# Row steps of the small triangular systems moved from VectorE to GpSimd in a hybrid encoder block

## The chip, the cores and the metric

The kernel runs on one core of one Trainium2 chip. The metric is the device time of one execution in microseconds, lower is better; the time of a kernel is the median of its runs. The engines are TensorE (PE; its weight loads are PEld), VectorE (DVE), ScalarE (ACT), GpSimd (POOL) and SyncE (SP), which issues most of the DMAs here.

## The reference

One layer of an encoder on 16 learned tokens and 1024 real ones, width 1024, float32: an input LayerNorm, a projection to the inputs of two mixers (neighbourhood attention and a bidirectional gated DeltaNet with 8 heads of 128), their gated sum, a LayerNorm, a mixture of 32 experts (top 1 group, top 2 experts in it), and a last LayerNorm. The part that matters is the chunked delta rule, for each head and both directions:

```python
m = jnp.where(strict, jnp.einsum('bhnid,bhnjd->bhnij', kb, k) * decay, 0.0)
rhs = jnp.concatenate([v * beta[..., None], kb * jnp.exp(gc)[..., None]], axis=-1)
sol = lax.linalg.triangular_solve(jnp.eye(C, dtype=q.dtype) + m, rhs, left_side=True,
                                  lower=True, unit_diagonal=True)
```

The kernel does not solve with a right side: it makes the inverse of the unit triangular matrix, first of its small diagonal blocks of 16 tokens, then level by level (16 to 32, 64, 128 tokens) with matmuls.

## The kernel before

The function `deltanet` handles the 8 heads in a software pipeline. It runs 11 rounds (`ROUNDS = GH + 3`) of 24 ticks (`TICKS`). In round i the engines work on up to four heads at once: head i is projected, convolved over 5 taps and normalised (stage a), head i-1 gets its decays, its Gram matrices and its inverse (stage b), head i-2 runs the scan over 8 tiles of 128 tokens, three ticks for each tile (stage c), and head i-3 is gated and stored (stage f). Each engine has one queue, and each queue's order is written out by hand as a loop over rounds and ticks; a semaphore wait in the queue holds back all that stands behind it. Several engines may be in different ticks at one time.

Steady rounds, which have stages a, b and c, are rounds 2 to 7. Round 1 has no scan, round 8 has no projection of q, k and v.

Stage b of head h goes like this. At ticks 1 and 2 VectorE weighs the Gram matrices (`weighed`, L1550). SP sends the 64 diagonal blocks of 16 x 16 to DRAM (`send_blocks`, tick 3) and fetches them back (`fetch_blocks`, tick 4) so that a partition holds one system: 64 systems of the forward direction and the same 64, turned, for the backward one. From tick 6 on:

- GpSimd has filled the unit matrix `solved` (`unit_of`, tick 5, L1729 and L1731).
- VectorE scales the blocks by beta (`system_of`, tick 6, L1559 for the forward half and L1560 for the backward half, which it also reverses).
- The row steps (`solve_rows`) are 15 pairs of small dependent instructions: an outer product of column j of the system and row j of the solution (L1572), subtracted from the rows below (L1576). Pair j works on (15-j) x (j+1) elements of each partition: 15, 28, 39, 48, 55, 60, 63, 64, 63, 60, 55, 48, 39, 28, 15, in all 680 and, with both instructions of a pair, 1360. Each waits for the semaphore `solve` that the one before it counted up. They go in four portions, at ticks 6, 7, 8 (four pairs each) and 9 (three pairs).
- VectorE turns the backward half back (`turn_back`, tick 9, L1581 and L1583).
- SP sends the solved blocks to DRAM (`send_solved`, tick 10, L978 and L979), and after these have landed it fetches them back in their places with eight DMAs (`fetch_solved`, tick 11, L985). Behind them in SP's queue stand the next head weights (L945) and decay tiles (L958) of the scan.
- VectorE spreads them over 128 x 128 tiles (`spread_blocks`, tick 13, L1588 first, then L1591, L1597 and, by `sides`, L1603), and GpSimd masks the turned ones (`sides_t`, tick 14, L1740).
- TensorE starts the first level with them (`level_x`, tick 14, L1143).

What else stands in the queues around ticks 6 to 12 of a steady round:

- VectorE: the taps of the convolution (`convolve`, L1470 for the first and L1473 for four more, ticks 6 to 8), `silu_of` (L1478, tick 9), `normed` (L1482, tick 11), three operations of the 16 learned tokens (`meta_level`, L1518 to L1522, ticks 6 and 10), and the scan: `with_beta` (L1628, two instructions at ticks 7, 10, ...), the residual (L1640, ticks 6, 9, 12) and the state (L1651, ticks 8, 11), for which TensorE's next step of the scan waits (L1171, at ticks 9, 12). Within a tick the scan comes first, the convolution next, stage b last.
- ScalarE: the tanh (L1290) between the last tap and `silu_of`, the square (L1294) behind it, for which TensorE's sums of squares wait (L1069, tick 10).
- GpSimd: `a_sides` (L1757, two instructions at ticks 0, 3, 6, ...), `queries` (L1749, two instructions at ticks 1, 4, 7, ...; each waits for a decay tile from ScalarE, L1386), `level` (L1723), and two small copies (L1787, tick 12). It has no work of stage b at ticks 6 to 9.

Of the kernel before, what the change touches and what calls it, by code (L numbers as in the profile page):

```python
# [18 lines left out]
ALU = mybir.AluOpType  # L19
# [3 lines left out]
P = 128  # L23
# [25 lines left out]
EDGE = 2 ** BASE  # L49
# [757 lines left out]
def deltanet(nc, io, keep):  # L807
# [10 lines left out]
    with ExitStack() as ctx:  # L818
# [47 lines left out]
        square = lambda a: a.rearrange("p (j i) -> p j i", i=EDGE)  # L866
# [590 lines left out]
        def _(v):  # L1457
# [93 lines left out]
                    ins.then_inc(done, 1)  # L1551

            def system_of(h):
                step = lambda n: v.wait_ge(solve, SOLVE * h + n)
                v.wait_ge(blocks_in, 32 * (h + 1))
                beta = keep["beta_block"][:, h, :]
                every = lambda a: a.unsqueeze(1).to_broadcast([64, EDGE, EDGE])

                v.tensor_tensor(square(system[0:64, :]), square(blocks[0:64, :]), every(beta[0:64, :]), ALU.mult).then_inc(solve, 1)  # L1559
                v.tensor_tensor(square(system[64:P, :]), square(blocks[64:P, ::-1]), every(beta[64:P, ::-1]), ALU.mult).then_inc(solve, 1)  # L1560
                step(2)


            def solve_rows(h, lo, hi):
                for j in range(lo, hi):
                    n = EDGE - 1 - j
                    step = lambda m: v.wait_ge(solve, SOLVE * h + m)
                    if j == 0:
                        v.wait_ge(unit, 2 * h + 2)
                    part = update[:, 0:n * (j + 1)].rearrange("p (i c) -> p i c", c=j + 1)  # L1570
                    step(2 + 2 * j)
                    v.tensor_tensor(part, square(system)[:, j, j + 1:EDGE].unsqueeze(2).to_broadcast([P, n, j + 1]),  # L1572
                                    square(solved)[:, j, 0:j + 1].unsqueeze(1).to_broadcast([P, n, j + 1]), ALU.mult).then_inc(solve, 1)
                    step(3 + 2 * j)
                    below = square(solved)[:, j + 1:EDGE, 0:j + 1]
                    v.tensor_tensor(below, below, part, ALU.subtract).then_inc(solve, 1)  # L1576

            def turn_back(h):
                v.wait_ge(solve, SOLVE * h + 2 * EDGE)

                v.memset(solved[64:P, 0:EE:EDGE + 1], 0.0).then_inc(solve, 1)  # L1581
                v.wait_ge(solve, SOLVE * h + 2 * EDGE + 1)
                v.tensor_copy(system[64:P, :], solved[64:P, ::-1]).then_inc(solve, 1)  # L1583
# [92 lines left out]
            for i in range(ROUNDS):  # L1676
                a, b, c, f = i < GH, 0 <= i - 1 < GH, 0 <= i - 2 < GH, 0 <= i - 3 < GH
                for t in range(TICKS):
                    if c:
                        scan(i - 2, t // 3, t % 3)  # L1680
                    if f and t == 3:
                        finish(i)
                    if b and t == 2:
                        meta_start(i - 1)
                    if b and t in (6, 10, 14):
                        meta_level(i - 1, (t - 2) // 4)
                    if a and t in (6, 7, 8, 12, 13, 14, 18, 19, 20):
                        convolve(i, t // 6 - 1, ((0, 1), (2, 3), (4,))[t % 6])
                    if a and t in (9, 15, 21):
                        silu_of(i, t // 6 - 1)  # L1690
                    if a and t in (11, 17):
                        normed(i, t // 6 - 1)
                    if c and t == 23:
                        gate(i)
                    if b:
                        k, at_level = level_of(t)
                        if t == 0:
                            args(i - 1, 0)
                            args(i - 1, 1)
                        elif t in (1, 2):  # L1700
                            weighed(i - 1, t - 1)
                        elif 6 <= t < 10:
                            if t == 6:
                                system_of(i - 1)
                            solve_rows(i - 1, 4 * (t - 6), min(4 * (t - 6) + 4, EDGE - 1))
                            if t == 9:
                                turn_back(i - 1)
                        elif t == 13:
                            spread_blocks(i - 1)
                        elif k and at_level:  # L1710
                            level_up(i - 1, k, at_level - 1)

        @block.gpsimd
        def _(g):
# [10 lines left out]
            def unit_of(h):  # L1725

                if h:
                    g.wait_ge(xs, 6 * h)
                g.memset(solved, 0.0).then_inc(unit, 1)  # L1729
                g.wait_ge(unit, 2 * h + 1)  # L1730
                g.memset(solved[:, 0:EE:EDGE + 1], 1.0).then_inc(unit, 1)  # L1731

            def sides_t(h, k, bt):
                bs = batch(bt)
# [25 lines left out]
            for i in range(ROUNDS):  # L1760
                a, b, c = i < GH, 0 <= i - 1 < GH, 0 <= i - 2 < GH
                for t in range(TICKS):
                    if c and t % 3 == 0:
                        a_sides(TT * (i - 2) + t // 3)
                    if c and t % 3 == 1 and TT * (i - 2) + t // 3 + 1 < TT * GH:
                        queries(TT * (i - 2) + t // 3 + 1)
                    if i == 1 and t == 22:
                        queries(0)
                    if b:
                        h = i - 1  # L1770
                        k, at_level = level_of(t)
                        if t in (3, 4):
                            level(h, BASE, t - 3)
                        elif t == 5:
                            unit_of(h)
                        elif k and at_level == 0:
                            sides_t(h, k, 0)
                            sides_t(h, k, 1)
                        elif k and k < LAST:
                            level(h, k + 1, at_level - 1)  # L1780
                    if a and t == 12:
                        g.wait_ge(kq_in, 2 * i + 1)
                        if i:

                            g.wait_ge(a_read, copied("meta", i, 0))
                        for at_col in (0, 32):
                            ins = g.tensor_copy(mkv[:, 0, at_col:at_col + META], kq[:, i % 3, 0, 0:META])  # L1787
                        ins.then_inc(mkv_in, 1)
                    if a and t == 22:
                        g.wait_ge(silu, 3 * i + 3)  # L1790
                        for at_col in (0, 32):
                            ins = g.tensor_copy(mkv[:, 1, at_col:at_col + META], vv[:, i % 2, 0:META])
                        ins.then_inc(mkv_in, 1)
# [1027 lines left out]
```

## Time and profile before

| | |
|---|---|
| Runs | 2375.13, 2373.36, 2366.94 us |
| Median | 2373.36 us |
| Profiled execution, its own time | 2369.12 us |
| Span of the profiled execution | 2367.3 us |
| Granted TensorE clock, mean | 0.968 |
| Stage of `deltanet`, rounds with row steps (heads 0 to 7) | about 440 us to 1300 us of the span |

The profiled execution was 2369.12 us long, 1.8 us more than its span, and 4.2 us below the median of the three runs. The profile's page gives the busy time of each engine over the whole span; the trace behind it gives each instruction with its start and duration, what its engine waited for before it, and the same sums for any stretch. Times of the trace are counted from the start of the span. The name of a tile is that of a large buffer (arena) for nearly all operands of this stage, so that lines tell the instructions apart, not names.

### The profile page before, as it was taken

How to read it: one execution, taken by the hardware profiler on the slowest of the kernel's cores; microseconds unless marked ns; L12 is line 12 of the kernel's file. 1: busy time of each engine (PE TensorE's matmuls, PEld its weight loads, DVE VectorE, ACT ScalarE, POOL GpSimd, SP SyncE). 2: the span in 40 equal slices, each digit the busy share in tenths (PEclk: the TensorE clock that was granted, in tenths of full speed). 3: DMA queues.
4: the chain of work that ended last, by engine and by line, in shares of the span. 5: the costliest groups of instructions: out<-in, count | busy, mean ns of one | idle time of the engine just before them, and what ended most of it. 6: DMA issues, size and time to landing. Idle time of an engine off the chain costs nothing. (4 is left out here: it accounts for less than half of the span.)

```text
span 2367.3 us, 24479 instructions
## 1 busy us (share of the span) xinstructions
PE 2175.3 (92%) x8320; PEld 1303.0 (55%) x8320; DVE 1026.5 (43%) x2286; ACT 641.8 (27%) x1569; POOL 588.6 (25%) x721
## 2 busy tenths in 40 slices
PE   5999998878999998989888799999999889999987
PEld 3566665556666666666665544444444544444433
DVE  5444444466667676676765311012123512111116
ACT  3333332333444444544442310000000011111110
POOL 7203400022424242434333201030113112321110
PEclk9999998998999999999999899999999989999999
DMA  7302101111121202020211225220225158888835
GB/s 254 86 4 60 37 27 41 48 29 40 35 62 33 64 26 64 25 64 26 63 47 49 70 102 194 87 91 14 70 90 196 80 207 326 336 321 311 321 130 217
DMA packets 130687, 257.09 MB, mean 109 GB/s; under 512 B 70992, under 2 KB 92816, under 8 KB 116992
## 3 DMA queue, kind: packets, MB, share of 16 engines
q1 hardware_dynamic: 114032, 235.48, 29.1%
q0 software_dynamic: 16528, 20.00, 2.7%
q8 instruction: 70, 1.15, 0.2%
q14 instruction: 57, 0.47, 0.1%
HBM read 236.36 MB, written 37.92 MB: 116 GB/s over the span
## 5 line engine op out<-in xcount | busy, mean ns | idle before, releaser
L1058 PE MATMUL gdn_bank<-hT,w_head 128*128 128x347 f32 (+2 forms) x1408 | 483.4, 489 | 11.5 <-ACT arena L1273 5.0
L1058 PEld LDWEIGHTS gdn_bank<-hT,w_head 128*128 128x128 f32 x1408 | 260.0, 193 | 165.0 <-issue 59.1
L2463 PE MATMUL tail_bank<-arena 128*128 128x512 f32 x544 | 244.1, 603 | 2.2 <-DVE arena L2189 1.2
L2303 PE MATMUL tail_bank<-hT,arena 128*128 128x512 f32 x448 | 194.6, 592 | 0.0
L449 PE MATMUL front_bank<-hT,arena 128*128 128x347 f32 (+5 forms) x512 | 179.2, 496 | 0.0
L2463 PEld LDWEIGHTS tail_bank<-arena 128*128 128x128 f32 x544 | 102.6, 194 | 120.0 <-issue 120.0
L1749 POOL TENSOR_TENSOR arena<-arena 128x128 f32<-128x128 f32 x128 | 76.6, 619 | 294.2 <-ACT arena L1386 259.1
L2303 PEld LDWEIGHTS tail_bank<-hT,arena 128*128 128x128 f32 x448 | 85.0, 190 | 105.1 <-issue 104.8
L307 POOL DMA_DIRECT2D arena<-in_bias x192 | 101.9, 540 | 149.5 <-DVE arena L689 147.5
L1473 DVE SCALAR_TENSOR_TENSOR arena<-arena,colv 128x1040 f32<-128x1040 f32 x96 | 129.9, 1353 | 1.9
L449 PEld LDWEIGHTS front_bank<-hT,arena 128*128 128x128 f32 x512 | 95.0, 194 | 56.8 <-issue 26.3
L2481 PE MATMUL tail_bank<-arena 128*128 128x512 f32 x272 | 122.5, 593 | 1.6 <-ACT arena L2583 1.6
L2038 DVE SCALAR_TENSOR_TENSOR arena<-arena,tail_bank 128x512 f32<-128x512 f32 x32 | 20.6, 683 | 235.9 <-PE tail_bank L2322 227.5
L2195 DVE SCALAR_TENSOR_TENSOR arena<-arena,tail_bank 128x256 f32<-128x256 f32 x34 | 14.3, 421 | 233.0 <-ACT arena L2577 233.0
L1740 POOL TENSOR_TENSOR arena<-arena,con 128x512 f32<-128x512 f32 x48 | 79.5, 1662 | 139.8 <-DVE arena L1597 59.5
L2322 PE MATMUL tail_bank<-arena 128*128 128x512 f32 x256 | 112.5, 592 | 0.0
L2346 PE MATMUL tail_bank<-arena 128*128 128x512 f32 x256 | 111.1, 593 | 0.0
L2665 POOL DMA_INDIRECT s_y<-arena,tail_y_index x32 | 31.8, 993 | 282.8 <-DVE arena L2203 276.1
L1757 POOL TENSOR_TENSOR arena<-arena,con 128x128 f32<-128x128 f32 x128 | 93.6, 750 | 0.0
L2540 ACT ACTIVATE arena<-tail_bank 128x512 f32<-128x512 f32 x28 | 15.2, 594 | 272.4 <-PE tail_bank L2303 272.4
L2322 PEld LDWEIGHTS tail_bank<-arena 128*128 128x128 f32 x256 | 48.7, 190 | 61.1 <-issue 61.1
L2346 PEld LDWEIGHTS tail_bank<-arena 128*128 128x128 f32 x256 | 48.4, 190 | 58.7 <-issue 58.7
(349 smaller groups left out, 3480.6 us busy)
## 6 DMA issues: line engine op xcount, KB each, us to landing
arena<-in_w_gate_up SPq DMA_DIRECT2D x34, 2048.0 KB, 8.6
arena<-in_w_down SPq DMA_DIRECT2D x34, 1024.0 KB, 11.9
w_head<-in_w_gdn SPq DMA_DIRECT2D x32, 512.0 KB, 4.1
arena<-in_w_merge SPq DMA_DIRECT2D x16, 1024.0 KB, 5.1
arena<-in_w_merge SPq DMA_DIRECT2D x16, 768.0 KB, 4.3
arena<-s_rows SPq DMA_DIRECT2D x8, 1024.0 KB, 6.7
arena<-s_rows SPq DMA_DIRECT2D x128, 64.0 KB, 3.5
arena<-s_y SPq DMA_DIRECT2D x8, 1024.0 KB, 11.9
```

What stands on the lines that cost most here:

```text
L307: eng.dma_start(dst, src).then_inc(bias_in[half][p % 2], 16)
L449: ins = pe.matmul(bank[6 + e % 2][:, 0:n], w[:, p % 2, c, m, :], hT[:, c, a:a + n], start=(c == 0), stop=(c == DC - 1))
L1058: ins = pe.matmul(abank(n)[:, 0:hi - lo], w[:, ld % 2, c, :], hT[:, c, lo:hi], start=(c == 0), stop=(c == DC - 1))
L1473: v.scalar_tensor_tensor(dst, src[:, j:j + L], taps[:, j:j + 1], dst, ALU.mult, ALU.add).then_inc(conv, 1)
L1740: g.tensor_tensor(et[:, bs, :], ft[:, h % 2, bs, :], four(side(k)), ALU.mult).then_inc(et_d, 1)
L1749: g.tensor_tensor(qd[:, n % 2, d, :], kq[:, h % 3, 1, tok(tile_of(d, s))], rt[:, n % 3, d, :], ALU.mult).then_inc(qd_d, 1)
L1757: g.tensor_tensor(at[:, n % 2, d, :], atc[:, h % 2, tile_of(d, s), :], incl[:, d, :], ALU.mult).then_inc(at_d, 1)
L2303: ins = pe.matmul(bank[q][:, :], w_gate[:, DC * q + c, :], hT[:, c, META + HALF * k:META + HALF * k + HALF], start=(c == 0), stop=(c == DC ...
L2322: ins = pe.matmul(bank[b + 1][:, :], w[:, NPAIR + c, :], og[k][:, c, :], start=(c == 0), stop=(c == GH - 1))
L2346: ins = pe.matmul(bank[MIX[t][f]][:, :], merged[k][:, c, P * (t % 4):P * (t % 4) + P], wo[:, c, HALF * f:HALF * f + HALF], start=(c == 0), ...
L2463: ins = pe.matmul(bank[2 + b % 2][:, :], xT[:, b % 2, c, :], w_up[b % RING][:, c, :], start=(c == 0), stop=(c == DC - 1))
L2481: ins = pe.matmul(bank[5 + f2][:, :], hidT[:, b % 2, f, :], w_dn[b % RING][:, f, HALF * f2:HALF * f2 + HALF], start=(f == 0), stop=(f == F ...
```

## The change

The row steps, all 30 instructions of each head, are issued by GpSimd instead of VectorE, with the same operands, at the same ticks 6 to 9 of GpSimd's own queue, behind `a_sides` (ticks 6 and 9) and `queries` (tick 7). VectorE keeps the scaling (tick 6) and the turn (now at tick 10, behind that tick's scan and `meta_level`). The wait of VectorE on its own two scaling instructions falls away, since GpSimd's first row step waits for the same count. The counts of the semaphore `solve` are as before.

```diff
             def system_of(h):
-                step = lambda n: v.wait_ge(solve, SOLVE * h + n)
                 v.wait_ge(blocks_in, 32 * (h + 1))
...
-                step(2)
-            def solve_rows(h, lo, hi):
...
-                    v.tensor_tensor(part, square(system)[:, j, j + 1:EDGE].unsqueeze(2).to_broadcast([P, n, j + 1]),
-                                    square(solved)[:, j, 0:j + 1].unsqueeze(1).to_broadcast([P, n, j + 1]), ALU.mult).then_inc(solve, 1)
...
-                    v.tensor_tensor(below, below, part, ALU.subtract).then_inc(solve, 1)
...
-                        elif 6 <= t < 10:
-                            if t == 6:
-                                system_of(i - 1)
-                            solve_rows(i - 1, 4 * (t - 6), min(4 * (t - 6) + 4, EDGE - 1))
-                            if t == 9:
-                                turn_back(i - 1)
+                        elif t == 6:
+                            system_of(i - 1)
+                        elif t == 10:
+                            turn_back(i - 1)
...
+            def solve_rows(h, lo, hi):
+                for j in range(lo, hi):
+                    n = EDGE - 1 - j
+                    step = lambda m: g.wait_ge(solve, SOLVE * h + m)
+                    if j == 0:
+                        g.wait_ge(unit, 2 * h + 2)
+                    part = update[:, 0:n * (j + 1)].rearrange("p (i c) -> p i c", c=j + 1)
+                    step(2 + 2 * j)
+                    g.tensor_tensor(part, square(system)[:, j, j + 1:EDGE].unsqueeze(2).to_broadcast([P, n, j + 1]),
+                                    square(solved)[:, j, 0:j + 1].unsqueeze(1).to_broadcast([P, n, j + 1]), ALU.mult).then_inc(solve, 1)
+                    step(3 + 2 * j)
+                    below = square(solved)[:, j + 1:EDGE, 0:j + 1]
+                    g.tensor_tensor(below, below, part, ALU.subtract).then_inc(solve, 1)
...
                         elif t == 5:
                             unit_of(h)
+                        elif 6 <= t < 10:
+                            solve_rows(h, 4 * (t - 6), min(4 * (t - 6) + 4, EDGE - 1))
```

## Rows read from the trace of the kernel before

**Rows 1.** Windows of one steady round each: busy us (count) by engine, granted clock.
```profile
592.00:704.00 112.00, 104.12 (x522) 74.17 (x521) 77.22 (x170) 50.75 (x118) 41.14 (x50) 1.00 0.16 47
704.00:815.00 111.00, 103.07 (x507) 72.93 (x506) 77.17 (x169) 49.24 (x118) 41.15 (x50) 0.98 0.17 47
```

**Rows 2.** Waits of TensorE, 704 to 815 us: in total, times, longest.
```profile
PE gdn_bank L1171 <- DVE arena L1651: 2.3, 1, 2.3
PE gdn_bank L1069 <- ACT arena L1294: 1.4, 1, 1.4
...
PE gdn_bank L1157 <- ACT arena L1381: 0.8, 1, 0.8
PE gdn_bank L1177 <- DVE arena L1640: 0.8, 1, 0.8
```

**Rows 3.** Timeline of VectorE, head 2: start, us, instruction, count, idle before.
```profile
685.04 0.42 DVE L1560 TENSOR_TENSOR arena<-arena,tabx 64x256 f32<-64x256 f32 x1
...
687.83 2.63 DVE L1473 SCALAR_TENSOR_TENSOR arena<-arena,colv 128x1040 f32<-128x1040 f32 x2
...
692.30 0.60 DVE L1651 SCALAR_TENSOR_TENSOR arena<-arena,tab,gdn_bank 128x128 f32<-128x128 f32 x2
...
699.65 0.29 DVE L1583 COPY arena<-arena 64x256 f32<-64x256 f32 x1
...
713.48 0.28 DVE L1588 TENSOR_TENSOR arena<-arena 128x128 f32<-128x128 f32 x1
```

**Rows 4.** Groups of VectorE, 460 to 1290 us: busy us, mean ns, idle before.
```profile
L1572 DVE TENSOR_TENSOR arena<-arena 128x15 f32<-128x15 f32 (+7 forms) x120 | 26.3, 219 | 4.1
L1576 DVE TENSOR_TENSOR arena<-arena 128x15 f32<-128x15 f32 (+7 forms) x120 | 26.0, 216 | 4.1
```

**Rows 5.** Lines L1757 and L1723 of GpSimd: duration ns min/median/max.
```profile
L1757 POOL TENSOR_TENSOR arena<-arena,con x128: 444/458/1482, 540.1 to 1352.3; 128x128 f32<-128x128 f32 x128
...
L1723 POOL TENSOR_TENSOR arena<-arena,con x48: 1257/1268/2266, 456.3 to 1285.9; 128x512 f32<-128x512 f32 x48
```

**Rows 6.** Groups of GpSimd from 1378 us on (L2632 waits for L2630 before it).
```profile
L2632 POOL TENSOR_TENSOR hT<-hT,arena 128x1024 f32<-128x1024 f32 x8 | 19.2, 2396 | 0.6
```

**Rows 7.** Timeline of GpSimd and VectorE where they meet, head 2.
```profile
696.59 1.42 DVE L1478 SCALAR_TENSOR_TENSOR arena<-arena 128x1040 f32<-128x1040 f32 x1
...
696.86 1.45 POOL L1757 TENSOR_TENSOR arena<-arena,con 128x128 f32<-128x128 f32 x1
...
697.93 0.45 DVE L1572 TENSOR_TENSOR arena<-arena 128x39 f32<-128x39 f32 x1
```

**Rows 8.** Timeline of TensorE, heads 2 and 7: scan step at tick 12, first level.
```profile
707.01 0.61 PE L1171 MATMUL gdn_bank<-arena 128*128 128x128 f32 x4
...
717.15 1.09 PE L1143 MATMUL gdn_bank<-arena 128*128 128x128 f32 x8
...
1270.43 1.13 PE L1143 MATMUL gdn_bank<-arena 128*128 128x128 f32 x8 [2.23 <-issue]
```

**Rows 9.** Timeline of VectorE: systems and spreading of heads 0, 3 and 7.
```profile
473.39 0.42 DVE L1560 TENSOR_TENSOR arena<-arena,tabx 64x256 f32<-64x256 f32 x1
...
499.79 0.28 DVE L1588 TENSOR_TENSOR arena<-arena 128x128 f32<-128x128 f32 x1
...
796.68 0.42 DVE L1560 TENSOR_TENSOR arena<-arena,tabx 64x256 f32<-64x256 f32 x1
...
826.80 0.28 DVE L1588 TENSOR_TENSOR arena<-arena 128x128 f32<-128x128 f32 x1
...
1247.43 0.42 DVE L1560 TENSOR_TENSOR arena<-arena,tabx 64x256 f32<-64x256 f32 x1
...
1257.15 0.29 DVE L1583 COPY arena<-arena 64x256 f32<-64x256 f32 x1
...
1266.80 0.29 DVE L1588 TENSOR_TENSOR arena<-arena 128x128 f32<-128x128 f32 x1 [3.36 <-DMA arena<-s_y]
```

**Rows 10.** Windows behind ticks 9 and 10 of heads 2, 3, 5: the clock stands third from the end.
```profile
699.00:703.00 4.00, 3.84 (x13) 2.57 (x14) 1.85 (x10) 3.95 (x10) 0.00 (x0) 1.00 0.16 37
811.00:815.00 4.00, 4.00 (x9) 2.38 (x9) 1.55 (x8) 3.48 (x9) 0.00 (x0) 0.57 0.14 33
...
1036.00:1040.00 4.00, 2.68 (x9) 1.81 (x10) 2.90 (x14) 3.77 (x8) 0.47 (x1) 1.00 0.10 25
```

More of the change, by code:

```diff
@@ L1560, in system_of @@
                 v.tensor_tensor(square(system[64:P, :]), square(blocks[64:P, ::-1]), every(beta[64:P, ::-1]), ALU.mult).then_inc(solve, 1)
-                step(2)
-            def solve_rows(h, lo, hi):
[L1565 to L1571, printed above, removed]
-                    v.tensor_tensor(part, square(system)[:, j, j + 1:EDGE].unsqueeze(2).to_broadcast([P, n, j + 1]),
-                                    square(solved)[:, j, 0:j + 1].unsqueeze(1).to_broadcast([P, n, j + 1]), ALU.mult).then_inc(solve, 1)
-                    step(3 + 2 * j)
-                    below = square(solved)[:, j + 1:EDGE, 0:j + 1]
-                    v.tensor_tensor(below, below, part, ALU.subtract).then_inc(solve, 1)
             def turn_back(h):
```

## The prediction

> **What bounds the kernel now.** I read the windows of whole rounds first. In a steady round TensorE is busy for 104.1 of 112 us and 103.1 of 111 us, VectorE for 77 us, GpSimd for 41 us [rows 1]. TensorE sets the pace, and only its idle time, some 8 us in a round, can be won. So the next view is TensorE's waits in one round. Three of them lie at ticks 9 and 10: 2.3 us for the scan's state from VectorE (L1651), 0.8 us for the residual (L1640), 1.4 us for the square behind the silu (L1294): 4.5 us of the 8 [rows 2]. The timeline of VectorE says why: between the end of `system_of` at 685.46 us and the end of `turn_back` at 699.94 us it works through the 30 row steps with taps, scan steps and silu between them, and the state comes at 692.30 us [rows 3]. The row steps take 52.3 us for eight heads, 6.5 us for a head, at 0.218 us each [rows 4]. That is what is moved off a queue for which TensorE waits.
>
> The other thing to see is the chain of stage b, since its end is also on TensorE's path: row steps, turn, DMA out, DMA back, spreading (L1588), first level (L1143). In the last head VectorE stands idle for it: turn's end at 1257.44 us, L1588 at 1266.80 us after 3.36 us idle for the DMA [rows 9]. So turn to spreading costs 9.4 us and no less. L1143 follows 3.6 us behind L1588, with TensorE idle 2.2 us [rows 8, 9]. In head 2, L1588 starts at 713.48 us, 13.5 us behind the turn, so 4.1 us of slack; the lag to L1143 is 3.7 us there too [rows 3, 8].
>
> **What is removed.** VectorE loses 6.5 us of row steps a head. In head 2 its three taps, the scan pieces and the silu come up without them, the state is there when TensorE has finished its projections, and the three waits of 4.5 us fall to about nothing. That is the ceiling: 4.5 us in each of seven rounds, some 31 us, if the chain on GpSimd keeps up. (Round 1 has no scan, but its square comes as much earlier.)
>
> **What is added on GpSimd, one step.** No row shows GpSimd with so few elements. A TENSOR_TENSOR of 128 elements takes 0.444 us undisturbed, one of 512 takes 1.257 us [rows 5]: 2.12 ns for an element and 0.173 us fixed. The 1360 elements of a head over 30 steps are 45.3 each: 0.269 us. Each waits for the one before; a dependent pair on GpSimd leaves 0.6 us idle in 8, 0.075 us each [rows 6]. So a step is 0.344 us, a head 10.3 us. Bounds: not below 0.173 + 0.075 = 0.25 us a step; above, the flat price of the nearest row, 0.444 + 0.075 = 0.519 us. I take the line, since it is drawn by two sizes of the same operation, but the end at 0.52 is open, because the many short strided rows of the operands have no counterpart.
>
> **Beside VectorE.** The rows where the two engines meet: while VectorE runs L1478 of 1.42 us, a GpSimd TENSOR_TENSOR of 128 elements lasts 1.45 us instead of 0.44, and ends 0.31 us behind it; the small L1572 behind that lasts 0.45 us instead of 0.22 [rows 4, 5, 7]. So a row step that meets a long VectorE operation loses 1.0 us, and the one queued next on VectorE loses one step's data part, 0.1 to 0.25 us. The page "SBUF — State Buffer" of the Trainium skill, section "Who interferes with whom", says that VectorE with two SBUF inputs and GpSimd exclude each other for a whole instruction; the trace agrees, with the 1.45 us.
>
> In the steady round four such long ones fall into the chain (L1473 three times, L1478 once): 4.0 us. Four L1628 of 0.3 us cost about 0.2 each, with the meta operations 0.7. On GpSimd's own queue the chain is also behind two `queries` and two `a_sides`, 4 x 0.44 = 1.7 us; both are ready by then (before, they ran at 681 to 684 us). Sum for a steady head: 10.3 + 4.0 + 0.7 + 1.7 = 16.7 us, and 0.5 us for the turn: 17.2 us, against 14.5 us now [rows 3]. VectorE itself is pushed by about 1 us in all, inside the idle time it has gained.
>
> **The sum for a head.** What counts is the distance from the end of `system_of` to L1588. It needs 17.2 + 9.4 = 26.6 us. Head 2 has 713.48 - 685.46 = 28.0 us [rows 3]: gain 1.5 us, not 4.5, for L1588 would now wait for the DMA by 3 us, and TensorE with it at tick 14. Heads 1 and 5 are like head 2. In heads 3, 4 and 6 the distance is 29.7 us (head 3: 797.10 to 826.80 us [rows 9]; the others 29.4 and 29.7), since the granted clock fell for some us at ticks 10 and 11 (0.57 in head 3, against 1.00 in heads 2 and 5 [rows 10]). There the gain is 3.1 us if such a fall is still covered by the wait, 1.5 us if it comes in the open at tick 14, where the idle time is now; I take 2.3. Steady heads: 3 x 1.5 + 3 x 2.3 = 11.4 us.
>
> Head 0 (no scan, so no `queries` or `a_sides`): 10.3 + 4.0 + 0.5 + 9.4 = 24.2 us against 499.79 - 473.81 = 26.0 us [rows 9]: gain 1.8 us. Head 7 (no taps, no silu) is already waiting for this chain: 10.3 + 0.7 + 1.7 + 0.5 + 9.4 = 22.6 us against 1266.80 - 1247.85 = 18.95 us [rows 9]: loss 3.6 us. Total: 11.4 + 1.8 - 3.6 = 9.6 us gained. The profiled execution would go from 2369.1 to 2359.5 us; its time lies 4.2 us below the median of the runs, so for the median: 2373.4 - 9.6 = 2363.8 us.
>
> **Where VectorE now stands in a wait.** `turn_back` at tick 10 waits for GpSimd, and behind it on VectorE are the state of tick 11 (L1651) and `normed` (L1482). TensorE wants that state for L1171 of tick 12, at 707.01 us before [rows 8], at 702.5 us with all 4.5 us won. The turn would end at 685.46 + 17.2 = 702.7 us, the state at about 703.2 us: 0.7 us of stall, inside the 3 us that tick 14 gives back anyway. SP's queue stands in `send_solved` some 3 us longer; behind it are head weights and decay tiles that are used several ticks later. GpSimd's `queries` of tick 10 moves from 696 to 703 us and is wanted at tick 14. These three I cost at nothing; if the chain were 5 us longer, the first would cost as much as tick 14.
>
> **Rivals.**
>
> 1. *The flat price (slower).* A row step on GpSimd costs what 128 elements cost, 0.519 us with its wait. For it: no row shows less than 0.444 us for the operation. Against it: the straight line through 128 and 512. The place is the same chain; the excess 0.175 us x 240 steps = 42 us is paid in full, since every head waits at tick 14: 2363.8 + 42 = 2406 us. It decides from 9.6 / 240 = 0.04 us a step on. The Trainium skill's page "GPSIMD Engine Reference", section "Engine selection", bears on it: elementwise work on GpSimd takes about twice VectorE's time. Twice 0.218 us, with the wait of 0.075, is 0.511 us, 2404 us, by an estimate from rows 4 under that rule; the rows of 128 elements agree with it, the line does not.
> 2. *The waits only change places (same).* A step costs 0.36 to 0.41 us, or the granted clock falls at tick 14 in each round. For it: the gain rests on 1.5 us in a chain of 26.6, and a fall costs about 1.7 us (29.7 less 28.0). Then 2366 to 2380 us; centre 2373.
> 3. *The whole ceiling (faster by much).* GpSimd slips its steps into VectorE's gaps and loses nothing to it: 4.7 us less a steady head. Then all 4.5 us of seven rounds are won and head 7 loses 2.9: 2373.4 - 28.6 = 2345 us. Against it: the 1.45 us row.
>
> **How the numbers follow.** A change within 0.3% (7 us) is about what a measurement of this kernel cannot tell from none. Chances: forecast 0.42, with a range of its own of 2354 to 2366 us; rival 1 0.26 (2380 to 2406); rival 2 0.27; rival 3 0.05. So faster 0.47, same 0.27, slower 0.26. The range of 2351 to 2399 us leaves out rival 3 and the far end of rival 1, some 0.15 together.
>
> **What the profile after would show.** GpSimd's row steps at 0.2 to 0.31 us undisturbed and up to 1.4 us beside L1473; VectorE's L1651 of tick 8 no more a wait of TensorE; turn's end about 17 us behind `system_of` in steady heads and 13 in head 7; L1588 released by the DMA in each round; TensorE idle some 2 to 3 us before L1143. The prediction is wrong if an undisturbed step costs 0.44 us or more, if a step loses much more or less than 1 us to a long VectorE operation, or if TensorE waits at tick 12 as well.

## The result and the profile after

The changed kernel takes 2344.74 us (median of four runs, 2343.88 to 2346.76) against 2370.15 us for the kernel before (four runs, 2365.98 to 2375.13): ratio 0.9889, 95% interval 0.9874 to 0.9905. That is 1.1% faster. The forecast was faster by 0.4%, and 2344.74 us lies below its range. The profiled execution took 2343.88 us with a span of 2342.1 us, 25.2 us less than the profiled one of before.

The head of the page after: GpSimd has 240 instructions more, VectorE 240 fewer.

```profile
span 2342.1 us, 24479 instructions
...
PE 2170.9 (93%) x8320; PEld 1302.0 (56%) x8320; DVE 977.7 (42%) x2046; ACT 639.7 (27%) x1569; POOL 670.6 (29%) x961
```

Windows of the kernel after, for [rows 1 and 10]: two steady rounds, then the stretch of all steady rounds, then the stretch behind head 7 (busy us and count by engine; the granted clock is third from the end).

```profile
597.00:704.00 107.00, 102.81 (x513) 73.23 (x512) 70.07 (x140) 50.24 (x117) 50.80 (x81) 1.00 0.17 50
704.00:811.00 107.00, 102.75 (x515) 73.75 (x516) 69.99 (x138) 50.24 (x117) 50.85 (x80) 1.00 0.17 49
545.00:1190.00 645.00, 616.81 (x3089) 441.37 (x3087) 420.14 (x829) 295.55 (x695) 306.91 (x480) 1.00 0.17 50
1240.00:1344.00 104.00, 84.97 (x406) 63.67 (x407) 41.79 (x102) 32.10 (x90) 34.91 (x52) 0.84 0.16 52
```

A steady round, from one first level (L1143) to the next, is down from 111.6 us (113.3 us where the granted clock fell on the way) to 107.7 us. In the windows above TensorE is busy for 102.8 of 107 us; VectorE gave up 7 us, GpSimd took on 9.7 us. Between 545 and 1190 us the granted clock stays at 1.00, its 2.4 GHz level, where before it fell to half, 1.2 GHz, four times, for 3.4 us each, behind the waits of ticks 9 and 10.

Waits of TensorE in the kernel after, 704 to 811 us, for [rows 2] (total, times, longest):

```profile
PE gdn_bank L1090 <- ACT arena L1336: 0.9, 1, 0.9
PE gdn_bank L1157 <- ACT arena L1381: 0.8, 1, 0.8
PE gdn_bank L1069 <- ACT arena L1294: 0.8, 1, 0.8
PE gdn_bank L1076 <- ACT arena L1294: 0.7, 1, 0.7
PE gdn_bank L1143 <- issue: 0.6, 1, 0.6
```

The 2.3 us for the state (L1171) and the 0.8 us for the residual (L1177) are gone, and the 1.4 us of L1069 is 0.8 us. The wait of 3 us at L1143 that the prediction put in their place isn't there.

Timeline of VectorE in the kernel after, head 2, for [rows 3]. The lines have moved: system_of ends with L1559, turn_back is L1564 and L1566, the spreading starts with L1571, the state is L1634.

```profile
675.34 0.42 DVE L1559 TENSOR_TENSOR arena<-arena,tabx 64x256 f32<-64x256 f32 x1
...
691.78 0.07 DVE L1564 MEMSET arena<- 64x16 f32 x1 [4.39 <-POOL arena L1727]
691.89 0.39 DVE L1566 COPY arena<-arena 64x256 f32<-64x256 f32 x1
692.31 0.60 DVE L1634 SCALAR_TENSOR_TENSOR arena<-arena,tab,gdn_bank 128x128 f32<-128x128 f32 x2
...
697.59 2.62 DVE L1473 SCALAR_TENSOR_TENSOR arena<-arena,colv 128x1040 f32<-128x1040 f32 x2
700.40 0.29 DVE L1571 TENSOR_TENSOR arena<-arena 128x128 f32<-128x128 f32 x1 [0.19 <-DMA arena<-s_y]
```

VectorE stands 4.39 us for the last row step and loses nothing by it. The system ends at 675.76 us, the turn at 692.28 us, and L1571 starts at 700.40 us: 16.5 us for the chain, 8.1 us from turn to spreading, 24.6 us in all. The landing comes 0.19 us after VectorE is done with its taps (L1473), which stand ahead of the spreading in any case. TensorE follows, in its own timeline:

```profile
693.66 0.61 PE L1171 MATMUL gdn_bank<-arena 128*128 128x128 f32 x4
...
704.04 1.13 PE L1143 MATMUL gdn_bank<-arena 128*128 128x128 f32 x8
...
811.76 0.91 PE L1143 MATMUL gdn_bank<-arena 128*128 128x128 f32 x6
```

The row steps on GpSimd, same head (30 instructions from 675.90 to 691.71 us; the ones shown are the first six, a pair of the largest, and the last):

```profile
675.90 0.31 POOL L1723 TENSOR_TENSOR arena<-arena 128x15 f32<-128x15 f32 x1 [9.70 <-DVE arena L1559]
676.29 0.23 POOL L1727 TENSOR_TENSOR arena<-arena 128x15 f32<-128x15 f32 x1
676.60 1.11 POOL L1723 TENSOR_TENSOR arena<-arena 128x28 f32<-128x28 f32 x1
677.79 1.27 POOL L1727 TENSOR_TENSOR arena<-arena 128x28 f32<-128x28 f32 x1
679.14 0.25 POOL L1723 TENSOR_TENSOR arena<-arena 128x39 f32<-128x39 f32 x1
679.47 1.34 POOL L1727 TENSOR_TENSOR arena<-arena 128x39 f32<-128x39 f32 x1
...
685.49 0.29 POOL L1723 TENSOR_TENSOR arena<-arena 128x64 f32<-128x64 f32 x1
685.86 0.32 POOL L1727 TENSOR_TENSOR arena<-arena 128x64 f32<-128x64 f32 x1
...
691.49 0.22 POOL L1727 TENSOR_TENSOR arena<-arena 128x15 f32<-128x15 f32 x1
```

A step takes 0.21 to 0.32 us where nothing is in its way, and 0.3 to 0.4 us from one start to the next. Four of the 30 meet a long operation of VectorE and take 1.11 to 1.34 us.

**Where the 25.2 us are.** I follow the start of L1143, head by head. Head 0 has it at 498.83 us, 4.6 us earlier; 2.0 us of that was there before its system_of, ahead of the change (in the kernels below that system ends anywhere between 469.8 and 475.4 us, so this part is scatter), and 2.6 us is the distance from system to spreading (26.0 to 23.3 us). The six steady heads take 637.3 us (498.83 to 1136.12) instead of 665.2: 27.9 us. Head 7 gives back 1.9 us (101.8 to 103.7). Behind head 7, 3.7 us are lost up to the last scan matmul of TensorE (103.8 us against 100.1, at a granted clock of 0.84 against 0.88), and 1.7 us in the rest of the program. 4.6 + 27.9 - 1.9 - 3.7 - 1.7 = 25.2. The 3.7 us need not come from the moved row steps: experiment 1, which has them on VectorE, takes the same 103.8 us at 0.84 there. What makes this stretch longer or shorter stays open; over all the kernels below it takes 100.5 to 106.4 us, at clocks of 0.90 to 0.78. The question is why the steady heads gave 27.9 us and not 11.4.

### The profile page after: what moved, and what is told of

It reads as the page before. It is cut to its first block and busy times, and to the rows that moved or that the text cites. A ratio compares the mean times of both kernels' runs of the same rounds, so it can differ in the third digit from the quotient of the medians.

```text
span 2342.1 us, 24479 instructions
## 1 busy us (share of the span) xinstructions
PE 2170.9 (93%) x8320; PEld 1302.0 (56%) x8320; DVE 977.7 (42%) x2046; ACT 639.7 (27%) x1569; POOL 670.6 (29%) x961
## 5 line engine op out<-in xcount | busy, mean ns | idle before, releaser
L1473 DVE SCALAR_TENSOR_TENSOR arena<-arena,colv 128x1040 f32<-128x1040 f32 x96 | 129.4, 1348 | 2.0
L1753 POOL TENSOR_TENSOR arena<-arena,con 128x128 f32<-128x128 f32 x128 | 83.6, 672 | 0.0
```

Source lines behind the costliest of these rows:

```text
L1473: v.scalar_tensor_tensor(dst, src[:, j:j + L], taps[:, j:j + 1], dst, ALU.mult, ALU.add).then_inc(conv, 1)
L1753: g.tensor_tensor(at[:, n % 2, d, :], atc[:, h % 2, tile_of(d, s), :], incl[:, d, :], ALU.mult).then_inc(at_d, 1)
```

## Experiments

The ratios are against the kernel before. Three sets of kernels shared a chip and its runs of the kernel before: the first four (before 2371.03 us), the next four (2372.76), the last four (2371.63). An edit that adds lines shifts those behind it, so the same instruction can have another line number than in the changed kernel.

**1. The new tick of the turn alone.** The kernel before, with turn_back at tick 10:

```diff
-                            if t == 9:
-                                turn_back(i - 1)
+                        elif t == 10:
+                            turn_back(i - 1)
```

> The kernel before with one thing of the change: turn_back at tick 10 instead of 9, the row steps still on VectorE. Theory Q (the gain is VectorE's queue freed of the row steps: TensorE's waits for the state, the residual and the square at ticks 9 and 10, 3.7 us a steady head, and with them the falls of the granted clock): no change, 2366 to 2374 us. Rival P (the place of the turn matters: scan and meta operations of tick 10 go ahead of it): some of the 26 us is here, 2350 to 2365 us.

Measured: 2372.44 us, ratio 1.0002 (0.9992 to 1.0012). The turn ends 15.6 us behind the system instead of 14.5, and the spreading stays 28.0 us behind it; TensorE's waits at ticks 9 and 10 are those of [rows 2]. So the new tick of the turn gives nothing, and the gain is in the row steps. (In head 7 alone the turn comes 2.5 us later, and that round is 103.0 us instead of 101.8; the time does not show it.) One more thing shows in head 7: turn to spreading is 8.12 us here, with the same DMAs and VectorE idle, where [rows 9] had 9.4 us:

```profile
1257.93 0.29 DVE L1583 COPY arena<-arena 64x256 f32<-64x256 f32 x1
...
1266.34 0.29 DVE L1588 TENSOR_TENSOR arena<-arena 128x128 f32<-128x128 f32 x1 [4.60 <-DMA arena<-s_y]
```

**2. No row steps at all.** What is left out is the row steps, so the unit matrix is turned and sent in place of each inverse, and the output is a different one. `system_of` counts `solve` up for the missing steps, so that the waits behind it are met. What remains shows how far any placing of the row steps can go.

```diff
-                v.tensor_tensor(square(system[64:P, :]), square(blocks[64:P, ::-1]), every(beta[64:P, ::-1]), ALU.mult).then_inc(solve, 1)
+                v.tensor_tensor(square(system[64:P, :]), square(blocks[64:P, ::-1]), every(beta[64:P, ::-1]), ALU.mult).then_inc(solve, 1 + 2 * (EDGE - 1))
...
-                        elif 6 <= t < 10:
-                            solve_rows(h, 4 * (t - 6), min(4 * (t - 6) + 4, EDGE - 1))
```

> The changed kernel with the 30 row steps of each head left out (the inverse of the small blocks is the unit matrix, so the output differs). Ceiling of what any faster chain could give. Theory Q: VectorE's queue is as in the changed kernel, so a steady round stays at 107 to 107.7 us between first levels; only head 7 and a little of heads 0 and 5 gain: 2330 to 2341 us. Rival C (the chain on GpSimd and the DMAs still holds back each steady round by 2 us or more): steady rounds of 105 us or less, 2310 to 2328 us.

Measured: 2343.47 us, ratio 0.9878 (0.9861 to 0.9894). A timeline of its TensorE has L1143 at

```profile
703.29 0.91 PE L1143 MATMUL gdn_bank<-arena 128*128 128x128 f32 x6
...
810.75 0.96 PE L1143 MATMUL gdn_bank<-arena 128*128 128x128 f32 x7
```

107.4 us apart, 0.3 us less than with all the steps on GpSimd. So in the steady rounds the change takes practically all that row steps can give. The time is 2.5 us above the upper end of what was expected, though the round of head 7 is 100.0 us instead of 103.7: behind it, up to the last scan matmul, this trace takes 106.3 us at a granted clock of 0.78, 2.5 us more than the changed kernel.

**3 and 4. More steps in the chain.** Four and twelve dependent multiplications of 44 elements, ahead of pair 12 (their result is not used):

```diff
+                    if j == 12:
+                        again = update[:, 0:44]
+                        for k in range(4):
+                            g.wait_ge(more, 4 * h + k)
+                            g.tensor_tensor(again, again, again, ALU.mult).then_inc(more, 1)
+                        g.wait_ge(more, 4 * h + 4)
```

> The changed kernel with 4 more dependent GpSimd operations of 44 elements in each head's chain (multiplications of a scratch stretch, output unchanged), about 0.35 us each, 1.4 us a head. It puts back in every head about what the prediction had the DMA round trip too long by. Theory Q with the finding that DMA landing and VectorE's taps end within 0.2 us of each other: the delay is paid in full, 8 x 1.3 = 10 us, so 2354 to 2358 us, steady rounds of 109 us. Rival S (slack as in the kernel before, where L1588 came 4 us behind the landing): 2344 to 2348 us.

> As the last one with 12 more steps, 4.2 us a head. Theory Q: paid in full, 8 x 4.1 = 33 us, 2374 to 2382 us, steady rounds of 111.8 us, and falls of the granted clock may come back (1.7 us each). Rival S: 2345 to 2350 us.

Measured: with four, 2356.39 us, ratio 0.9936 (0.992 to 0.9953); with twelve, 2379.07 us, 1.0036 (1.0026 to 1.0045). Both lie in their expected ranges. Against 2344.74 us that is 11.7 us for 32 steps and 34.3 us for 96: 0.36 us a step both times, all of it in the time. The distance from system to spreading goes from 24.65 to 26.1 us in most steady heads with four, the round from 107.7 to 109.2 us. So the chain does sit on TensorE's path, with no slack; it is just shorter than I thought. The price of a dependent step can be read here too: system to turn grows by 1.4 us for four and 4.1 us for twelve, 0.36 and 0.34 us each, near the forecast 0.344. (These steps work on one contiguous stretch of 44 elements; those of the row steps themselves are below.) With twelve a second stall shows in the waits of TensorE, 590 to 760 us:

```profile
PE gdn_bank L1172 <- DVE arena L1635: 6.6, 2, 3.3
```

It is the scan step of tick 12 (L1171 in the changed kernel), which waits for the state of tick 11, which is queued on VectorE behind the turn and now arrives 3.3 us too late in each head. The falls of the clock are back.

**5 and 6. Half of the row steps on each engine.** First half on GpSimd (ticks 6 and 7) and second on VectorE (ticks 8 and 9), then the other way round. Both engines have a `solve_rows` here, and GpSimd's ticks are cut to its half; the lines on VectorE's order are:

```diff
-                        elif t == 10:
-                            turn_back(i - 1)
+                        elif t in (8, 9):
+                            solve_rows(i - 1, 4 * (t - 6), min(4 * (t - 6) + 4, EDGE - 1))
+                            if t == 9:
+                                turn_back(i - 1)
```

```diff
-                        elif t == 6:
-                            system_of(i - 1)
+                        elif t in (6, 7):
+                            if t == 6:
+                                system_of(i - 1)
+                            solve_rows(i - 1, 4 * (t - 6), 4 * (t - 6) + 4)
```

> The row steps of pairs 0 to 7 (ticks 6 and 7) on GpSimd, those of pairs 8 to 14 (ticks 8 and 9) on VectorE, turn at tick 9. Theory Q: VectorE comes to tick 8 at 679 us of the changed kernel's head 2 and then stands until GpSimd's pair 7 ends (686 us there), with the residual and the silu of tick 9 behind it; TensorE waits some 5 us at ticks 9 to 10, so a steady round is 111 to 114 us and the time 2368 to 2390 us, no gain or slower than before. Rival W (what counts is only how much work VectorE has): half of the gain, 2355 to 2360 us.

> Pairs 0 to 7 (ticks 6 and 7) on VectorE, pairs 8 to 14 (ticks 8 and 9) on GpSimd, turn at tick 10. Theory Q: the wait for the state at tick 9 (2.3 us) stays, those for the residual and the square shrink (0.8 and 0.6 of 1.4 us); steady rounds of 110.2 us without a fall of the clock, 2358 to 2364 us. Rival W: half of the gain too, 2355 to 2360 us, but with the wait at tick 9 halved as well.

Measured: 2391.41 us, ratio 1.0081 (1.0064 to 1.0098), and 2361.32 us, ratio 0.9957 (0.994 to 0.9974). The first is slower than before, with half of VectorE's steps gone, and 1.4 us above what was expected of it. TensorE's longest wait in it, 590 to 760 us:

```profile
PE gdn_bank L1177 <- DVE arena L1637: 4.6, 1, 4.6
```

VectorE's second half waits at tick 8 for GpSimd's first, with the scan's residual (L1637) queued behind:

```profile
698.00 0.46 DVE L1569 TENSOR_TENSOR arena<-arena 128x63 f32<-128x63 f32 x1 [4.58 <-POOL arena L1743]
```

The other order, inside its expected range, keeps 1.9 us of the wait for the state (L1171 <- L1648) and 1.1 us at L1069, and its rounds of 109.9 us lie between 111.6 and 107.7; in two of them the clock still fell, and they take 111.3 us. In these two kernels the handover decides, not the number of steps: on VectorE nothing that TensorE needs soon may stand behind a wait for GpSimd before tick 10.

**7. The way back in two DMAs.** The fetch of the solved blocks in two DMAs of 64 partitions instead of eight of 16:

```diff
-                back = solved_dram.rearrange("(e b i c) -> b i e c", b=TT, i=EDGE, c=EDGE)
-                for b in range(TT):
-                    sp.dma_start(blocks[EDGE * b:EDGE * b + EDGE, :].rearrange("p (e c) -> p e c", c=EDGE), back[b, :, :, :])\
+                back = solved_dram.rearrange("(e p c) -> p e c", p=P, c=EDGE)
+                for b in range(2):
+                    at = slice(P // 2 * b, P // 2 * (b + 1))
+                    sp.dma_start(blocks[at, :].rearrange("p (e c) -> p e c", c=EDGE), back[at, :, :])\
...
-                v.wait_ge(solved_in, 16 * TT * (h + 1))
+                v.wait_ge(solved_in, 16 * 2 * (h + 1))
```

> The changed kernel with the solved blocks fetched back by two DMAs of 64 partitions instead of eight of 16 (same bytes): five sixths of the 3.8 us of issue on SP fall away. If the two land in 2.2 to 3.5 us, the distance from turn to landing falls from 8.1 to 5.5 to 7 us. Theory Q: steady rounds are already at what VectorE's taps and TensorE allow (0.2 us of wait each), so only heads 0, 5 and 7 gain: 2339 to 2344 us. Rival C (the chain still costs in every head): 2325 to 2335 us.

Measured: 2338.95 us (2330.53 to 2340.72), ratio 0.9852 (0.9829 to 0.9875), at the lower edge of what was expected. Where nothing else holds the spreading (heads 0 and 7), turn to spreading falls from 8.1 to 6.2 us. In a steady head it falls only to 7.85 us, and there L1572 (the spreading) waits for nothing but VectorE's taps:

```profile
692.78 0.07 DVE L1565 MEMSET arena<- 64x16 f32 x1 [4.39 <-POOL arena L1728]
...
701.12 0.29 DVE L1572 TENSOR_TENSOR arena<-arena 128x128 f32<-128x128 f32 x1
```

The round is 107.4 us, that of the kernel without row steps. This is the ceiling reached from the other side: of the 1.9 us won on the DMA 0.3 us counts in a steady round, because the taps stand right behind.

**8. Two DMAs with twelve more steps.** Both edits together; by the chain alone, 1.9 us of the 12 x 0.36 = 4.3 us should have come back in each head.

> Both edits, 12 more steps and the fetch in two DMAs. Theory Q: what the shorter way back saves (about 2.6 us a head) is bought back in full now that the chain binds: 2379 - 8 x 2.6 = 2358 us (2354 to 2364). If the 12 steps cost by another way (GpSimd's own queue late for the scan), little is bought back: 2370 to 2380 us.

Measured: 2372.4 us, ratio 0.9999 (0.9986 to 1.0011): 14 us above the 2358 us that was expected, and inside the range of its alternative, though not by the way named there. Its VectorE, head 2, and the wait of TensorE, 704 to 818 us:

```profile
703.76 0.07 DVE L1566 MEMSET arena<- 64x16 f32 x1 [8.43 <-POOL arena L1735]
...
704.28 0.60 DVE L1636 SCALAR_TENSOR_TENSOR arena<-arena,tab,gdn_bank 128x128 f32<-128x128 f32 x2
...
712.04 0.28 DVE L1573 TENSOR_TENSOR arena<-arena 128x128 f32<-128x128 f32 x1
```

```profile
PE gdn_bank L1173 <- DVE arena L1636: 6.4, 2, 3.2
```

The wait for the state is 3.2 us, as it was with eight DMAs (3.3), and from the turn on VectorE has the same work of 7.8 us ahead of it up to the spreading, so a faster DMA buys little: from system to spreading heads 0 and 7 win 2.0 us each against experiment 4, but the six steady heads together take 660.1 us instead of 662.1, and the time is 6.7 us below. I had taken the DMA for the only gate at the end of the chain. There are two: the landing, and VectorE's queue behind the turn.

**9. The turn on GpSimd.** To free VectorE of its wait, turn_back, otherwise unchanged, is issued by GpSimd behind the last row step, and GpSimd then waits for the copy:

```diff
-                        elif t == 10:
-                            turn_back(i - 1)
...
+                g.tensor_copy(system[64:P, :], solved[64:P, ::-1]).then_inc(solve, 1)
+                g.wait_ge(solve, SOLVE * h + 2 * EDGE + 2)
...
                             solve_rows(h, 4 * (t - 6), min(4 * (t - 6) + 4, EDGE - 1))
+                            if t == 9:
+                                turn_back(h)
```

> The changed kernel with turn_back on GpSimd too, right behind the last row step, so that VectorE never waits for GpSimd at tick 10 (4.4 us in head 2 of the trace after). Theory G (two gates: the landing of the solved blocks, which comes 0.2 us late, and the state of tick 11 behind turn_back on VectorE, which comes 0.7 us early): without more delay in the chain the second gate is not shut, so nothing is won, and the turn may be a little slower on GpSimd: 2343 to 2350 us. Rival V (the wait of VectorE costs already): 2335 to 2341 us.

Measured: 2353.25 us, ratio 0.9917 (0.99 to 0.9935), 6.2 us slower than the changed kernel in the same set and 3.3 us above what was expected. System to turn grows by 1.0 us in a steady head, to 17.5 us, and its round from 107.7 to 108.7 us. The timeline of its GpSimd where the turn falls, then that of its VectorE:

```profile
697.00 0.12 POOL L1723 MEMSET arena<- 64x16 f32 x1
697.19 1.32 POOL L1725 COPY arena<-arena 64x256 f32<-64x256 f32 x1
```

```profile
697.01 1.24 DVE L1482 TENSOR_TENSOR arena<-arena 128x1040 f32<-128x1040 f32 x1 [0.55 <-ACT arena L1302]
```

The copy takes 1.32 us instead of 0.39 (on VectorE after, and on GpSimd undisturbed in the next experiment), and beside it VectorE, no longer waiting, has gone on to L1482. In the changed kernel VectorE's idle 4.39 us kept the end of GpSimd's chain clear.

**10. All three together.** Twelve more steps, two DMAs, the turn on GpSimd:

> 12 more steps, the fetch in two DMAs, and the turn on GpSimd. Theory G: with 12 more steps alone and with the short fetch, TensorE waited 3.2 us a head at tick 12 for the state behind turn_back; with the turn off VectorE that wait goes, and the chain is 20.0 + 0.7 + 5.5 = 26.2 us against the 24.4 that the taps need: 1.8 us in each of seven heads and 4.2 us in head 7 over the 2339 us of the short fetch, 2354 to 2362 us, and no wait of TensorE for the state at tick 12. If the 12 steps cost by something else on GpSimd's queue: 2368 to 2376 us as before.

Measured: 2393.58 us, ratio 1.0095 (1.0079 to 1.0112): 31.6 us above the upper end of what was expected. TensorE waits for the state no more, but now VectorE's taps of ticks 12 and 13 run beside the end of the chain, and system to turn takes 25.0 us where 20.7 were expected. GpSimd's timeline:

```profile
705.73 4.92 POOL L1720 TENSOR_TENSOR arena<-arena 128x44 f32<-128x44 f32 x12
710.73 0.78 POOL L1722 TENSOR_TENSOR arena<-arena 128x39 f32<-128x39 f32 x1
711.58 1.26 POOL L1726 TENSOR_TENSOR arena<-arena 128x39 f32<-128x39 f32 x1
...
713.55 1.09 POOL L1722 TENSOR_TENSOR arena<-arena 128x15 f32<-128x15 f32 x1
714.72 1.26 POOL L1726 TENSOR_TENSOR arena<-arena 128x15 f32<-128x15 f32 x1
```

TensorE then waits 2.4 us for `a_sides` (L1194 <- L1760), which is queued behind them, and 2.5 us at the first level (0.6 us in the changed kernel). The steady rounds take 114.35 us. Freed of one gate, the chain runs into a worse one.

**11. The changed kernel again**, beside the last set:

> The changed kernel itself, on the same chip as the others of this call: 2342 to 2348 us, 0.9889 of the kernel before. It also gives one more trace in which to see which heads have a late landing of the outgoing DMAs, and whether an instruction fetch is on the queues in those windows and in no others.

Measured: 2347.05 us (2344.74 to 2351.11), ratio 0.9905 (0.9888 to 0.9921). Rounds of 107.7 us as in the first trace, and 109.5 us for that of head 5 (109.0 there).

**12. The best of both.** Fetch in two DMAs; head 7, which has no taps to get out of the way, solved by VectorE as before. The lines on VectorE's order (`solve_rows` stands on both engines, and GpSimd's has `i < GH` added):

```diff
+                        elif 6 <= t < 10:
+                            if t == 6:
+                                system_of(i - 1)
+                            if i == GH:
+                                solve_rows(i - 1, 4 * (t - 6), min(4 * (t - 6) + 4, EDGE - 1))
+                                if t == 9:
+                                    turn_back(i - 1)
+                        elif t == 10 and i < GH:
+                            turn_back(i - 1)
```

> A candidate beyond the change: fetch in two DMAs, and head 7, which has no taps beside it, keeps its row steps and its turn on VectorE (ticks 6 to 9, as in the kernel before). Theory: its chain to the turn is 12.6 us on GpSimd and 9.6 us on VectorE, and head 7 waits for it in full: 3 us less than the short fetch alone, 2334 to 2338 us. If head 7's chain is not on the path that sets the end: 2338 to 2341 us.

Measured: 2334.16 us (2328.6 to 2337.12), ratio 0.9837 (0.982 to 0.9854). The steady rounds are 107.4 us, the round of head 7 is 99.1 us (103.7 in the changed kernel, 102.3 in experiment 7). It is the fastest version: 37.5 us ahead of the kernel before and 12.9 us ahead of the changed one in the same set.

## Why the prediction missed

**What bounds the kernel: right.** Head 2's three waits at ticks 9 and 10 were worth 3.7 us (2.3, 0.8 and 0.6 us of the 1.4), and another 0.5 us came ahead of system_of (below). Experiment 2 puts the ceiling at 4.2 us a round (111.6 less 107.4), against the forecast 4.5.

**A step's price: right.** 0.344 us forecast. In head 7 of the changed kernel, with no taps beside them, the 30 steps take 11.87 us with 1.66 us of `queries` and `a_sides` between them: 0.34 us each. Experiments 3 and 4 have 0.36 and 0.34 us. Undisturbed a step takes 0.21 to 0.32 us, as said. Rival 1's 0.519 us is out. The Trainium skill's "GPSIMD Engine Reference", section "Engine selection", would have a step at about twice VectorE's time. At these 15 to 64 elements the trace does not agree: it shows 0.27 us against 0.218 us [rows 4], about 1.25 times.

**Beside VectorE: right in number and price.** Four steps of head 2 met a long operation, 4.97 us in all for four that cost 0.27 us alone: 3.9 us against 4.0 forecast. The page "SBUF — State Buffer" of the Trainium skill, section "Who interferes with whom", says that of VectorE with two inputs in SBUF and GpSimd the one waits for the other's whole instruction. The trace agrees with it in each of the four, and in the copy of 1.32 us in experiment 9.

**The chain: 0.7 us too long.** 17.2 us forecast, 16.5 us measured in a steady head; in head 7 13.2 us forecast (10.3 + 0.7 + 1.7 + 0.5), 12.6 us measured. It is the term of 0.7 us for the small scan and meta operations: the 26 steps of head 2 that met no long operation average 0.275 us, those of head 7 0.273. Over six steady heads: 4.1 us.

**Turn to spreading, "9.4 us and no less": the step that failed.** It takes 8.1 us in seven of eight heads after, and 9.4 us in one. I read it in head 7 of before, the only one with VectorE idle, and took its value for the value. Its outgoing DMA was one of the late ones. From SP's queue (DMA issues: start, us, count) the first fetch, L985, tells when the send has landed; head 2 before and after:

```profile
699.97 0.47 SPq L978 DMA_DIRECT2D s_y<-arena  x1
700.48 0.60 SPq L979 DMA_DIRECT2D s_y<-arena  x1
703.93 3.77 SPq L985 DMA_DIRECT2D arena<-s_y  x8
```

```profile
692.31 0.47 SPq L978 DMA_DIRECT2D s_y<-arena  x1
692.82 0.60 SPq L979 DMA_DIRECT2D s_y<-arena  x1
694.89 3.76 SPq L985 DMA_DIRECT2D arena<-s_y  x8
```

3.99 us behind the turn before, 2.62 us after. Before, five of the eight heads show 2.62 us and heads 2, 5 and 7 show 3.99, 3.61 and 3.86. The heads that the forecast was read from, 2 and 7, are both late ones; head 0, in the same trace, has 2.62 us. This term alone took 5 x 1.23 = 6.1 us off the forecast of the steady heads: 8.1 us would have made the need 25.3 us in place of 26.6, and the forecast with it 10 us lower over all eight heads. Experiment 1, which leaves the row steps where they were, shows 8.12 us in head 7: it isn't the change that made it faster.

**A gain that was not priced.** The system comes 0.5 us earlier behind the L1143 of the head before (1.1 us in head 1; 3.95 us over six heads). Before, GpSimd's `a_sides` of tick 9 ran beside the taps ahead of system_of; after, it stands in the queue among the row steps, and runs while VectorE is in its wait. L1473 there is 1.30 us instead of 1.38, the scaling's first instruction 0.41 instead of 0.67 us. Experiment 2, with no row steps to hold `a_sides` back, loses the 0.5 us again: from L1143 to the end of the next system it takes 80.0 us, as before (79.9), against 79.4 in the changed kernel.

**The clock.** I took 2.3 us for heads 3, 4 and 6, fearing that each fall would show at tick 14. In the trace after no fall comes there between 540 and 1190 us, and 3 x 0.8 = 2.4 us are back (1.9 us with the distances unrounded). Without waits at ticks 9 and 10 the falls behind them are gone; with 12 more steps, and so waits at tick 12, they return. In the second trace of the changed kernel (experiment 11) one fall of 3.4 us comes, at 1032 us, behind head 5's late landing. The traces show falls and waits side by side; no run here holds one and moves the other.

The steady heads: 11.4 + 6.1 + 4.1 + 3.95 + 2.4 = 27.95 us, measured 27.9 us; that the two meet to 0.1 us is luck of the rounding. Head 0 gave 2.6 us in this distance (1.8 forecast): 1.2 us from the DMA, less 0.4 us by which its chain was longer than summed. Head 7 lost 1.9 us (3.6 forecast), 1.2 us from the DMA and 0.6 from the chain. 2.0 us was scatter ahead of the change, and the 5.4 us lost behind head 7 were in no forecast. Together 25.2 us instead of 9.6. The base was also 3.2 us high: I predicted from 2373.36 us, while four runs give 2370.15.

**The second wait: it did not come.** The state of tick 11 was to arrive 0.7 us late; in the changed kernel it ends 0.75 us ahead of TensorE's L1171 at 693.66 us. Of the 1.45 us between the two, 0.6 us is the shorter chain, and 0.9 us that TensorE came to L1171 later than I had it. The warning that 5 us more in the chain would make it a stall holds in experiments 4 and 8: 12 steps (4.3 us) make it 3.3 us.

**The signs of being wrong.** None of the three came: a step is not at 0.44 us, it loses 1 us beside a long operation, and TensorE does not wait at tick 12. The 9.4 us was not among them. Of what the profile was to show, the idle time of 2 to 3 us before L1143 is missing (0.6 us).

**The rivals.** Rival 2 has neither of its causes: the step is at 0.34 us, and no fall came at tick 14. Rival 3, at 0.05, gave 2345 us, but its mechanism, steps that lose nothing to VectorE, is not what happened: the 3.9 us are there. The distance was simply 2 us shorter than summed, and a round needs hardly less than those 24.6 us: at 24.4 and 23.8 us, in experiments 7 and 2, it is 0.3 us shorter. Three errors of a size of 0.5 to 1.3 us lay on one side, in a sum whose result was 1.5 us; a distribution of such errors belonged in the range, and its low end should have reached the ceiling of 2342 us.

## What to carry to other kernels

Before a latency read off one wait becomes a fixed term, take it in every repetition that the trace holds, at the queue where it can be seen alone (here the issue of the next DMA); the one place where it shows openly may be the one where it was late. A gain that is a small difference of two long chains has the errors of both: let the range reach to the ceiling, which is measured by leaving the work out. When work moves to an engine that others wait for, list everything queued behind that wait, and what will now run beside it: here VectorE's idle 4.4 us was worth keeping, and giving it up by moving the turn cost 6 us.

## What the runs showed of the hardware

**Late small DMAs.** The DMA view of the kernel before, 699 to 705 us, and of the changed one, 907 to 913 us (tile, count, KB each, us to landing):

```profile
q8 instruction: 1, 0.02, 1.3%
...
s_y<-arena SPq DMA_DIRECT2D x2, 64.0 KB, 2.7
```

```profile
s_y<-arena SPq DMA_DIRECT2D x2, 64.0 KB, 2.0
```

In 14 traces of eight heads each, 16 of the 112 trips from turn to fetch take 3.0 to 4.5 us, and two more 2.73 and 2.75 us; the others take 2.61 to 2.66 us. Each of the 18 has a packet of the instruction queue q8 between 0.15 and 2.33 us behind the issue of the first send. The reverse does not hold: nine trips that are on time have such a packet too, head 2 of the changed kernel among them (0.68 us behind the issue). So a packet there is not enough to make a trip late, and as no experiment moves the instruction traffic, the cause stays open. What a late trip costs can be read: in the changed kernel it is head 5, whose round is 109.0 us and not 107.7, since the slack is gone.

**Collisions depend on who waits.** The same row steps and the same copy cost 0.2 to 0.4 us or 1.1 to 1.3 us according to what VectorE runs then. A wait on one of the two engines is also protection for the other (experiments 9 and 10).
